# Samples' down-projection on the tiles of the last prompt group, and a decay matrix from four fp32 products

### Which function is being tuned?

```python
# gated delta rule, per chunk
decay = exp(where(i >= j, g[i] - g[j], -inf))          # g = cumsum(log_a)
a_mat = where(i > j, (k*beta) @ k.T * decay, 0)        # all chunks
intra = (q @ k.T) * decay                              # needed where outputs are made
...
# ConvFFN, prompts and samples with the same weights
up, new_ffn_buf = causal_dwconv(h2 @ w_up, ffn_buf, w_ffn_conv)
u, gate = split(up, 2)
x = x + gt2 * ((silu(gate) * u) @ w_down)
```

### Which lines change?

The samples' products with w_down are made in the same step as the last prompt group's, with the tile that is loaded for it, so the tiles are no longer loaded for `gr` = 8. The samples' 11 units of the up-projection now come between the last seven units of the last prompt group, the prompt group's last unit being the last of all. For blocks without queries VectorE first makes one column set, g - ln(beta) - ln|k|/2 as the kernel holds them, in `S[:, 56:60]`, and TensorE makes four fp32 products of it instead of eight. The recorded order of all engines' streams is another one from the start of the feed-forward's group work on.

```diff
 for _u in range(11 - LAG):
-    SEQ += [(NG, _u), (NG - 1, _u + LAG)]
-SEQ += [(NG, _u) for _u in range(11 - LAG, 11)]
+    SEQ += [(NG, _v) for _v in range(11 * _u // (11 - LAG), 11 * (_u + 1) // (11 - LAG))] + [(NG - 1, _u + LAG)]
...
                 D_ = bank("gD", b)
                 pe.wait_ge(*D_.vacant())
-                for h in range(4):
-                    ins = pe.matmul(hs(D_.ap, h), lhsT=S[:, 8 + h:9 + h].to_broadcast([128, 128]), rhs=lt, start=h == 0, stop=False, skip_group_check=True)
                 if is_qo(b):
+                    for h in range(4):
+                        ins = pe.matmul(hs(D_.ap, h), lhsT=S[:, 8 + h:9 + h].to_broadcast([128, 128]), rhs=lt, start=h == 0, stop=False, skip_group_check=True)
...
+                row = 32 if is_qo(b) else 56
                 for h in range(4):
-                    pe.matmul(hs(D_.ap, h), lhsT=S[:, 32 + h:33 + h].to_broadcast([128, 128]), rhs=identf[:], start=False, stop=False, skip_group_check=True)
+                    pe.matmul(hs(D_.ap, h), lhsT=S[:, row + h:row + 1 + h].to_broadcast([128, 128]), rhs=identf[:], start=not is_qo(b) and h == 0, stop=False, skip_group_check=True)
...
                 dve.wait_ge(*bank("gc", b).ready())
+                if not is_qo(b):
+                    dve.tensor_tensor(out=S[:, 56:60], in0=bank("gc", b).ap[:, 0:4], in1=S[:, 0:4], op=ALU.subtract)
...
+                if not is_qo(b):
+                    dve.scalar_tensor_tensor(out=S[:, 56:60], in0=lnk, scalar=-0.5, in1=S[:, 56:60], op0=ALU.mult, op1=ALU.add)
...
-    TILES = [(gr, u) for gr in range(NG + 1) for u in range(11)]
+    TILES = [(gr, u) for gr in range(NG) for u in range(11)]
...
         def down(n):
             for x, (gr, u) in enumerate(TILES):
-                A, W_ = (A2[:, u] if gr < NG else AS[:, u]), wdn[n][x % NDR]
-                for blk in range(2 if gr < NG else 1):
-                    g = fbank("d", gr, n, blk)
+                W_ = wdn[n][x % NDR]
+                for A, k, blk in [(A2[:, u], gr, 0), (A2[:, u], gr, 1)] + ([(AS[:, u], NG, 0)] if gr == NG - 1 else []):
+                    g = fbank("d", k, n, blk)
                     if u == 0:
                         pe.wait_ge(*g.vacant())
                     if blk == 0:
                         pe.wait_ge(*wdn_dma[n][x % NDR].at(gr, u))
-                        pe.wait_ge(*up_dve.at("A", gr, u))
+                        pe.wait_ge(*up_dve.at("A", k, u))
                     for q in range(2):
                         ins = pe.matmul(g.ap, lhsT=A[:, q, blk * 128:(blk + 1) * 128], rhs=W_[:, q, :], start=2 * u + q == 0, stop=2 * u + q == FC - 1)
-                    if u == 0 and blk == 0 and gr < NG:
+                    if u == 0 and (k, blk) != ((gr, 1) if gr < NG - 1 else (NG, 0)):
                         yield
...
-                dve.wait_ge(*down_pe[n].at(gr, 10))
+                dve.wait_ge(*down_pe[n].at(min(gr, NG - 1), 10))
```

More of the change, by code:

```diff
@@ L3282 @@
             "bA1abK1A2bK2abK2bI2H1abbH2abH1A2babbK1abA1H2bU2U1abU2U1bU6abA2U6U1bU6U1abU2A6bU1U6abU2U1U6U0bU5U2abU1U6U0bU5abU2U1bA6abU0U6bA5abU2U1A5bU5U0abA6U2bU6U5abU0U1U2bU"
-            "6U5abD0U1U2babD6DbU1E5abDU2U1bDA2DabE2EU1bDU1abEDU1bEEabU1EDbDU1abEEU1bDEabU1EDbEU1abU6U0A1bU1abA6U1U0bU6U1abA0U6U1bU0U6abU2U1U5bU0U6abU2bU1abU5A0U6bU0U2abA1U5U"
-            "6U0U1A2U5bD0A2U6baU2D1DU5DU2U6DDU5bE2E6DaU5bEDDU5EbDA5baEU5EbEU5abEDU5bEEU5aDbEU0U1U5bU0U1bU5aU0EA5U1bU5U2abU6U0U1A5bU6U0U1aA6bU5U6bU0U1U5U6U2abU0A1U5U1U6bA2U0a"
@@ L3285 @@
-            "bU5U1A2bA6aD5D0DU1U6U2bDU1U6DE2bU1DU6aU1bDA6DU1U6bU1U6abDU1DbU6E1EEbaU6EEU6bEU6abEDA6DbU6U5U0baA6U0U5bEEEabA5EbU5U2baU1U5U2U0U5bU0U2baU1U6U5U0U2bU1abU6A5U5bU0U2"
-            "A1abU6A1A0bU1U2U6aU1bD0U5U2D6DU1bU5U2abDDDA1U5U2U1U5E2bE1EEU5DabEU5EEbU5DabDU5EbDU5abEDU5bEDU5U0aU6U5A0bEU6U0A5U6A0U5U6bEU5abU2U1U5bU6U2abA5U1U6U0U5bU2A1U6U0abA"
-            "1U5A2U6bU5U2U0abU1U6U5U2U0bD1U6abU5U2U0A6U5E6E2EbU0EU5EbEU5aU0ED5DbU0DEU0DbDU0DEU0aDDU0bDU0abDEU0DbA1EU5abA1U0A5U1bU5U1bEaU5U6U1U2U5bU6U1U0abU5U6U2bU1A0aU6bU0U5"
@@ L3288 @@
-            "A2U1U6bA2A0U1U6U3D4D2DU1DbU3U1U6E0U5DU3DDE1U6EA5U3EU5U7EU3EU5A7U6U3U5U7DA6U5U7A6U5U7U3U6EEU3U6U7EU5U3U6U7EF5DDU6U7U5A3U6F7EU5U3U6U5A7EU3F6DA5A6U5U3U6DU5U3U6F4U2"
-            "U5U3U6U2F5U4U5U7A0U3F6U2U6U4U0A5F7U1E3A7A2F7E6D4EU0U1D7DU2U0DF1DEU1U0DEF1U2U1A0DF5U0U2U1DU2U0U1U5EDU2DU5U2EU1U0DDU1U2EU1U7U2U4EEU7U1U0EU5EU2U4U7U5U1U6U3U2U4U0U7"
-            "U5U2U6U3U4U0U1U7U5U4U6U0U1U3D2U7U5D1U0DU7DU5DU7U0U3DU0DU3U0DDU7DU0DU7U3G5G7G0G3G5U6G4G6U7DG7G0U2G1E2E3EEU5U5EG5U4EU4D6DU4DEU7U4EU4U7EU4DDEU4DEEG4G1G0G5DG2E3DEG7"
@@ L3291 @@
-            "DG4EDDEG1EEG0G5EEEG6EE"
+            "6U5abU0U1U2bU6baU5U0A1bU1U2U6abU5U0bE1baU2U6U5bD0abD2DDbU5E6abEEbDabDU5DbDU5abEEA5bDU5abEEA5bU5DabEU5DbDA5abU2EU5bU0EabU2EU5bU0U1abU2U5bU0A1abU2U6U5U0bU1U2A6U5a"
+            "U6A0U1A0bbU5U2U0aU1U6U5bU2U0bU1U6abU5bA1E6D0abE1EU5EU2bEU5U2aEbU5U2bEU5U2abED5U2DbDU2abDDA2bDU2abDEU2bDA2abDU2EEU2bDaA2bDU2bU0U5U2U0abU5U2U0EbU5U2A0U5U0U2U6U5A0"
+            "U2U6A0U5A2U6U5U2U0U6U5aU2U0U6U1bbU5A2aU0U2bU6U1U5bU0abU2U6U1bE5D0abD2DE6EU1bDEU1aDbEA1bEU1aDbDA1bU1EaDbU1EEA1bU1DaEbU1DbEDU1abDEU1U2bU0U1U2aU0U1U2bA5U0U1U2bU5U0"
@@ new lines @@
+            "U1A2aU6A2U0A1U6U2U0U1U6U5U2U0U1bbU6U5U2abE0A1D6E5U1EEU2bU1U2aEbU1U2bEU1U2aEbD1U2DbDU2aDbDU2bDA2abDU2EbEA2baDU2EbDU2abDEA2bU2DaEbU2U1U6bU2U1U6U2U1abU0A5U6U2U1U5U"
+            "0bA6U2U1A6U5U0A2U1U5U2U0U1U5U6U2aU0U1bU5bA6E2D0U6U1aU5U6U1U5U6bbU1E5ED6aU1DbEU1bDEA1abDU1DbEU1aDbEA1bU1EaDbU1EbDA1aEbU1DbEU1aDbEU1bDU1U0U6U1U0U6U1A2aU0U6U1U2bbA"
+            "0U6U1A0U5U3A6U5U0U3U6U5U0U3U1U6bU5U0U4E3D2E1EEA6D5DU6U0U4U6U7U0U4U6DDA7U0U4A7U0U6A4U0U6U4U7U0U6U4EU7F0EU0U6U4U7DA0DF6EU6U0U4U7A6EF4U0A4U7U0A4F7U6DU4U7U6F0U4EDU6"
@@ L3292 @@
+            "U7U4F0U6DEU4U6A7U0U4EDF0U6U0A4U7EU6A0DU7U6A2F7U5U7D6E2E0D5U4U3F7EDU4U7EU3DU4F7DU7U4A3EDU3F4U7U1U3U4U7U1EDU3EU4DU7EU1U3U4DEU1U7U3DU4EU7U3U1DU4DU7EU3EU1U7U5U3U1U6"
+            "U4U7U5U3U6U1U4U7U5U6U3U4U1U0U2U7U5U6U1U3U4U0D2U7U5U6D1U3D4DU7U0DU5U6U3U7DDU5U0DU5U3U7U6DE5E0DU3DU6E3EU7U6EU7EDG7EG7EG7DEG2EG2G1G7EG7EG7G1EG1G7G2G5G1G7G6G0G2G5G1"
+            "G7"
         ),
@@ L3309 @@
             "bodahahohohbjajabjjjaabaabaaAbaaKbAAAaabKaKaKHbaaAbaHaHHbKaaAHbCCabaCbbCbCaSaSCSCbCCaSaSCSbCCaAaCSCSbCSCaAaASCSbCSCaCabSCaAaCSCbSCaAaSCCSbSCCaaCSCSbSCCaAaCCSbCS"
[L3310 to L3315, removed]
+            "CSaAaASCSbCSCCaaACCCSSbSCaaCCCSbCSSaaSCSbCSCCaabaSSSCabaaCbCaaAbCaaSSSbCaaCbaaACAAbCCaaSSSbCCCaCaCSSbCSaCAaCSCSCSCbAaCSSCSCaCbCSSCSCACaCaSSCSbACACaCaCCSSCSbAaSa"
+            "CSSCbCCaaSCSCSbCCaaSCSSbCaaAbCaaCbSSSababCbCbaaCAAACbCSCSCSaCaCSCSSCCAbCSCSCSCACSCSCSCSCSCSCACAACCaSSaSCCbAaCSCSCSaCbSCSCSCaCaCCSbSCSCaaSSCSbCaaAbCaabCaSSCSabCA"
+            "AaAaCbCaaSSCSCbCCCaSCSCSCaACSCSCSbCACSCSCSaCaCSSCSCCAAACSCSCSCbCSCSCSACaaCSSCSbCCaaSCSCSbCCaaSCSSbCaaCbAaaCbSSSaaCbCaabCAaAAaCCCSSCSCbaSCSCSCCAaCSCSCSCAbCSCSCSC"
+            "CSSCSCCAAACSCSCSCaaCSCSCSACbCSCSCSCaaSCSCSCbCaCSaSSCbAaaCbCaaSSSbCaaCbaaCAAbACaaSSCSbCCCCSCSCSCAaaCSCSCSCAbSCCSSCCCSSCSCACAACCCSSSCbSCSCSCbbACCSCSCSCSCSCSCCACSC"
+            "SSCCSCSCSCACAACCCSSSFCCSCSCSAFCCSCSCSACFCSSSCCFCACSCSFSCCAACSCSCSFCCSCASCSCFSCSCASCCSCSCSFCCAAASCSCSFCCCSSCFSCCASCSFSCCCCCCSCSSCSSCSCCCSCSCSCCCCSCSSCSCSSCCCCCCS"
+            "SSCSCSSCCCSCSSCCCCCCSSSCCSSCSCCCSCCSSCSCSSCCCSCSCSCCCCSCSSCCSSCSCCSCSSCCCSSSCCCSSS"
         ),
@@ L3333 @@
             "gmmgpjbajbjgedjeemapggmbgjbgmgjgeemgmhmjbmjmjgbjmgdpmgbpgmjjmgbojojodgbohogmjjogmbgdggmbmjjmgbjemegjembejgmjebhmeejejmmmbmmjmjbdoemomooojomjbemdemmjjbddooobhdjo"
-            "oojjdjjbjjbIbbAbAKbKIAAbHKbHKbHHACCCCbaCbCCCCCAaCCCCbSCCCCbACCCCCCSbCCCCCCCCSbACCACCCCCCbSACCbCCCCCCSbACCCCCCCSCAbCCCCCCSCCbCCCCCCCCSbACCACCCCbSCCCCbCCCCSbCCCCb"
-            "CSCbCCCCbCCSbCOCOCCbCOCCCCCACCCSCbCOCCCAbCCCSCCCbCCACCCSCACCCCCbCCCASbCCCCCCCCSCCCCCCCACbSACCCCCCCCSACCCCACCCCSbCCbCSCbCCCCbCCSCCOOCbCCCCCCCCCCCOSbCCOCCCCCSCCCC"
@@ L3336 @@
-            "ACCCCCSaACCCCCCCCbSAACbCCCCCCACSabCCCCCCCCSbCCACCCCCCSACbCCCCSACCCCACCCCSCCCbCCCCSCCCCbCCCSCCCbCCCCSbOOCCCCCCAbCCCCSAbOOCCCCCCCCCCCCSbACCCCCCCSCbCACCCACSCCbCCCC"
-            "CCCCCSAbCCCACCCCSCCCCCCACCCASbCCCCCCbSCCCCCCCCSCCbCCSCCbCCCCbCCOSOCCCCCCbCCCCCCSACCACCCCSOOCCAACCCCCCCCbCCASbCCCCCCCCSCCCACCCCACSbCCCCCCCCSACCCCCCCSCACCCCCCCSCb"
-            "CbCCCSCCCCCCCSCbCCCCCCSCCbCCCCbOCOCSCCbACCACCCCCOCOCCSCCCbCCACCCCCASACbCCCCCCCSCCCCCCCCSCCCACCCSCACCCCCCCSCACCbCCACCbCCCSCCCCCCCSCCCCCCSCCCCCCCACCCCSACCCCCCCCSA"
@@ L3339 @@
-            "ACCCCCCCSCACCCCCCSCCCCCCCCCCSCCCCCCSCCAACCCCCSCOCOCCACCCCCCCASCOCCCCCCCSCOCCCCCCSCCCCCACCCCCCCCSACCCCCCCCCCCSCAACCCCCCCSCCCCCCCCCCCCCCSCCCCCCCCCCSCCCCCCCCSCCCCC"
-            "OOCCCCCSCCCCCCCCCCSCCCOCCOCCCCCSCCCCCCCCCCSCCCCCCCCCCSCCCCCCCCCCSCCCCCCCCCCCCSCCCCCCCCCCCSCCCCCCCCCSCCCCCCCCCCCSCCCCCCCCCSCCCCCCCCSCCCCCCGCCCGCSCGCOCOCCGSGCCGCC"
-            "GCCCCGCSCCCCCCGCCSGCCCCGCOOSGGGGOGGOGGGGG"
+            "oojjdjjbjjbIbbAbAKbKIAAbHKbHKbHHACCCCbaCbCCCCCAaCCCCbSCCCCbACCCCCCSbCCCCCCCCSbACCACCCCCCbSACCbCCCCCCSbACCCCCCCSCAbCCCCCCSCCbCCCCCCCCSbACCACCCCCCSbCCCCCCCCSbCCCC"
@@ new lines @@
```

(16 more changed lines are left out.)

### Where does the old version spend its time?

One profiled execution on the slowest core, in us unless ns is written; L12 is line 12 of the kernel. 1 busy time (PEld: TensorE's weight loads), 2 busy tenths in 40 slices (PEclk: granted clock), 3 DMA queues, 4 the chain that ended last, 5 costly groups with the idle time before them and its releaser, 6 DMA issues.

```text
span 2734.8 us, 66381 instructions; the slowest of 8 cores (2678.6 to 2734.8 us)
## 1 busy us (share of the span) xinstructions
PE 2284.5 (84%) x25523; PEld 1589.1 (58%) x25523; DVE 1791.6 (66%) x4327; ACT 1948.1 (71%) x3762; POOL 995.0 (36%) x887
## 2 busy tenths in 40 slices
PE   2567979889799788888878987877799999999887
PEld 1335656566476566556656665755466666666563
DVE  3566777777677666666656666644476777777685
ACT  0333667788788788777768887866698788876562
POOL 2244443433434434333433342331332333333342
PEclk8788999999999999989989998887899999999998
DMA  9676432313688878887998775499725544453536
GB/s 154 119 150 142 95 87 48 109 32 94 137 134 154 165 138 156 154 149 124 166 172 141 141 146 141 116 160 173 166 89 150 158 141 129 136 157 116 144 100 186
DMA packets 383481, 367.12 MB, mean 134 GB/s; under 512 B 167780, under 2 KB 336156, under 8 KB 382991
## 3 DMA queue, kind: packets, MB, share of 16 engines
q1 hardware_dynamic: 313423, 256.42, 37.0%
q0 software_dynamic: 69744, 106.46, 25.7%
HBM read 385.79 MB, written 55.66 MB: 161 GB/s over the span
## 4 chain that ended last, share of the span: by engine, by line
PE 43%; DMA 17%; ACT 16%; DVE 11%; issue 7%; POOL 3%; SPq 2%; another core or an unknown queue 2%; DVEq 0%; POOLq 0%; ACTq 0%
PE z L156 22%; PE pt L156 14%; PE po L156 8%; ACT AR L156 7%; DMA wide<-wide 4%; DMA wide<-cache_k,s_idx 4%; ACT early L156 2%; SPq L156 2%; DVE early L156 2%; DVE C L156 2%; DMA early<-w_ada 2%; DVE AR L156 2%; ACT E L156 1%; DMA wdn<-wdnd 1%
## 5 line engine op out<-in xcount | busy, mean ns | idle before, releaser
L156 ACT ACTIVATE AR<-z 128x1024 bf16<-128x1024 f32 (+2 forms) x604 | 584.3, 967 | 213.9 <-PE z L156 198.6
L156 PE MATMUL z<-AR,cbf 128*128 128x512 bf16 (+1 forms) x1120 | 307.6, 395 | 51.8 <-ACT AR L156 46.6
L156 ACT ACTIVATE AR<-AR 128x1024 bf16<-128x1024 bf16 (+3 forms) x299 | 305.9, 1023 | 12.9 <-DVE AR L156 10.1
L156 DVE TENSOR_TENSOR AR<-AR 128x1024 bf16<-128x1024 bf16 x256 | 194.4, 759 | 121.4 <-ACT AR L156 119.1
L156 POOL TENSOR_TENSOR E<-E,C 128x512 f32<-128x512 f32 (+1 forms) x99 | 121.5, 1227 | 287.9 <-ACT E L156 285.6
L156 PE MATMUL z<-QTa,AR 128*128 128x256 bf16 (+1 forms) x1152 | 180.3, 281 | 42.7 <-ACT AR L156 35.1
L156 DVE SCALAR_TENSOR_TENSOR C<-z,wfc,C 128x256 f32<-128x256 f32 x338 | 159.9, 481 | 54.8 <-ACT C L156 49.2
L156 PEld LDWEIGHTS z<-AR,cbf 128*128 128x128 bf16 x1120 | 101.4, 101 | 152.8 <-ACT AR L156 62.0
L156 PEld LDWEIGHTS z<-QTa,AR 128*128 128x128 bf16 x1152 | 102.5, 100 | 86.6 <-issue 59.6
L156 ACT ACTIVATE early<-early 128x1024 f32<-128x1024 f32 (+1 forms) x144 | 141.6, 983 | 13.2 <-DVE early L156 12.7
L156 POOL DMA_INDIRECT wide<-cache_k,s_idx x64 | 69.2, 1082 | 190.5 <-DMA wide<-wide 155.0
(11 more groups left out here) (690 smaller groups left out, 6191.2 us busy)
## 6 DMA issues: line engine op xcount, KB each, us to landing
AR<-krec SPq DMA_DIRECT2D x288, 192.0 KB
wdn<-wdnd SPq DMA_DIRECT2D x198, 256.0 KB, 3.5
xt<-xp SPq DMA_DIRECT2D x47, 512.0 KB, 4.2
krec<-rec SPq DMA_DIRECT2D x32, 384.0 KB
xr<-x1d SPq DMA_DIRECT2D x34, 256.0 KB, 3.9
wide<-w_ada POOLq DMA_DIRECT2D x16, 512.0 KB, 7.8
x1d<-xt SPq DMA_DIRECT2D x16, 512.0 KB, 3.0
yp<-yo SPq DMA_DIRECT2D x32, 256.0 KB, 2.8
```

Source lines behind the costliest of these rows:

```text
L156: ins = make(*a, **kw)
```

### What were the times without the change?

| what | value |
|---|---|
| time, median of 3 runs (lowest to highest) | 2720.82 us (2714.54 to 2736.77) |
| the profiled execution | 2736.31 us; span 2734.8 us on the slowest core, 2678.6 us on the fastest |
| PE / DVE / ACT / POOL busy, share of span | 84% / 66% / 71% / 36% |
| chain that ended last | PE 43%, DMA 17%, ACT 16%, DVE 11%, issue 7% |
| loads of w_down tiles | 198 x 256 KB, 3.5 us to landing (median) |
| 2000 to 2200 us, PE busy | 188.95 us of 200 |
| 2640 to 2680 us, PE busy | 34.22 us of 40 |
| 2700 to 2735 us, PE busy; DMA share | 17.67 us of 35; 0.65 |

### What did the forecast say?

At the kernel's end two limits were taken to meet: TensorE's down-projection waiting for w_down tiles, and the serial chain of results. 5 us lost, 6 won in the mixer, 6 by loads and order: 7 off 2721, 2714 us, range 2688 to 2738.

### What happened to the run time?

The edit saved 0.53% of the run time.

| | before | after |
|---|---|---|
| median of 17 runs (lowest to highest) | 2733.47 us (2714.54 to 2869.15) | 2717.79 us (2705.23 to 2855.13) |
| ratio after to before, 95% interval | | 0.9947 [0.9921, 0.9973] |
| profiled execution, span of its slowest core | 2734.8 us | 2794.6 us |

The change makes the kernel 0.5% faster, about 14 us. In some runs cores had a lower granted clock and took longer, in the profiled execution after too (mean clock 0.87 to 0.89 against 0.93 to 0.94 before): the ratio leaves these runs out, the medians in the table hold them, and of that execution only the feed-forward of cores 0, 1, 4 and 5 is read, which took 766 to 768 us there as against 849 to 858 us on the other four.

A forecast was written before the change was run, and what follows sets the result against it.

The forecast's parts named there:

- Six us from fewer fp32 products in the mixer: Mixer: eight blocks drop four fp32 products each, 9 to 17 us of TensorE work; at TensorE's 43% of the chain, 6 us won.
- The tail gives nothing and perhaps loses 5 us: Kernel's end: tile waits shrink, but results queue behind a later last activation; about 2740 us against 2734.8, perhaps 5 us lost.
- all six results follow the last down-projection: Kernel's end: last down-projection at about 2705 us, then all six results in one chain, about 5.5 us each.
- Six us from fewer loads and the new order: Feed-forward: 22 fewer w_down tile loads of 256 KB and reordered streams, which may take back some stalls; 6 us won.
- The other side: Kernel's end: six results queue fully behind a late last activation and the new order adds stalls: 2738 us; slower had 0.13.

### Why was the prediction right, and where its terms were off?

The whole came out 0.5% faster, 14 us (7 to 21), the median at 2717.79 us. The prediction was 7 us less than before, at 2714 us between 2688 and 2738 us. The main cause of the gain is the decay matrix of the eight blocks without queries: with that part alone the kernel took 0.9963 [0.9934, 0.9993] of the time, and the mean span of the eight cores fell by 8.8 us (give or take 3). With the shared tiles and the new order alone it took 0.9980 [0.9948, 1.0012], and the mean span fell by 3.6 us (give or take 3.4); the feed-forward, from the first product of the up-projection to the end, was about as long with them (767.1 and 768.4 us) as before (767.2 us).

Point by point:

- *Six us from fewer fp32 products in the mixer.* The mechanism held and the term was too small by the middle values: the decay part alone won 10 us (2 to 18). Two errors in it went against each other. The work taken off TensorE was counted as 9 to 17 us from groups of eight records of 1.1 to 2.1 us; over the eight cores it measured 5.1 to 9.6 us, 7.5 us on the average. Issued in a row such a record costs 0.11 us (28.0 us for 256), eight of them 0.9 us; a group's length also holds the end of its last record, 0.28 us long, while the next product is already under way, and the group of 2.1 us ran where the granted clock was 0.5. And only about 43% of the work, TensorE's share of the chain, was expected to arrive. With five rounds of the products instead of one, 28 us more of TensorE's time made the kernel some 24 us slower, and the mean core span 25 us longer. A share of the chain over the whole span is not the rate at which time passes in one place. The 7.5 us of work and the 8.8 us of the mean span agree within the scatter. That 6 us came as near as it did is partly luck: 43% of the 7.5 us would have been 3 us, and the whole of the 9 to 17 us would have been 13 us at its middle.
- *The tail gives nothing and perhaps loses 5 us.* This held: from the last product of the up-projection to the end it took 37.2 us before and 44.5 us with the sharing and the new order alone. The step "all six results follow the last down-projection" was wrong in part: one half of the columns is finished about 10 us ahead of the other, and the first add began 9.5 us before the last product with a w_down tile (2730.94 and 2740.4 us). A result costs 5.8 us (5.5 expected), and 8.3 us where the gate is loaded again (8.5 expected). So only 26 to 27 us stand behind that last product, not the 35 us of the sum; in return the product comes 16 to 18 us earlier in the feed-forward than before and not 20 us. That the chain of residual loads binds is shown by leaving five of them out: the last stage fell from 26 to 19 us.
- *Six us from fewer loads and the new order.* The size held for the first stage, the cause was only half named. The time from the first to the last product of the up-projection fell by 6 us, and a run that left out the samples' history loads in the old order had nearly the same 6 us: the old order ran into that load for 5 to 8 us in every core, and the new one for 1.1 us at most. The waits for tiles, which the prediction read as 21.5 us of TensorE, are a sum over products and weight loads (9.9 and 11.6 us on that core); with the 22 loads left out and all else as before the kernel was 8 us faster. The change spends most of both gains, or all of them, in the chain of results at the end: the three stages together were 767.2 us before and 768.4 us with this part alone. The tail and this term together were put at 1 us won; measured were 1 us lost by these stages and 3.6 us won by the mean core span, and the two are not told apart.
- *The other side*, six results queued behind a late last activation and new stalls: the queue came, the new stalls didn't.

The term that was mis-sized is the mixer's, 6 us where 10 were measured; the interval (2 to 18) does not exclude 6.

### What carries over to other kernels?

Sharing a loaded tile between two groups ties the earlier group's results to the later group's end: before saving the load, count the results that will then leave in a row, and what each one needs (here a load into one buffer and an add, 5.8 us each). Price a few removed instructions by the engine's busy time over the whole stage with and without them, on all cores (here 5.1 to 9.6 us between cores), not by the lengths of single rows, and test how much of it reaches the end by issuing them several times over. In a kernel with recorded orders, a change of order can be worth as much as the change it comes with (here some 6 us of the first stage), so compare stage by stage what each engine waited for before the gain is given to the edit. Before waits are added up, look whether they are those of one engine.

### What did the runs show of the hardware?

An fp32 product of 128 columns stands in the trace as two records (32 products less were 64 records less), and 256 more records cost TensorE 27.7 us on core 1, 0.216 us a product (0.219 us over the eight cores). The Trainium skill, "FP8 and Floating Point Precision", section "TensorE Precision Notes", has true FP32 at four passes through the array. By that rule 128 fp32 columns cost as much as 512 bf16 columns, and the trace agrees: in the run with five rounds, on core 1, eight bf16 products of 512 columns began at 241.15 us and the next group at 242.87 us, 0.215 us each, at a granted clock of 0.99 between 238 and 243 us.

```profile
241.15 1.89 PE L156 MATMUL z<-winb,early 128*128 128x512 bf16 x8
242.87 0.39 PE L156 MATMUL z<-Yk 128*128 128x128 bf16 x4
```

The time until the feed-forward began differs between cores of one execution by more than 50 us (1909 to 1966 us before), though all run the same program, while the feed-forward's length differs by 7 us (763.2 to 770.5 us). What makes the first vary was not tried. For a change behind the mixer, the stage's length over eight cores told more than the runs' times did, down to the 4 us by which its mean differed between kernels with the same feed-forward.
